# Reordering the dense pieces that fill the attention steps of a mix stage

### What is the reference?

```python
n = rms_norm_2(h, norm_g[i, 1])
(aq, ak, av, bq, bkc, bvc, bks, bvs, bkw, bvw, bgate,
 cq, ck, cv, ga, gb, gc) = split_cols(n @ w_in[i], IN_SPLITS)
...
ya = diff_attention(aq, ak, av, bias_a, lam, lam_init, diff_subln[i])
yb = nsa_attention(bq, bkc, bvc, bks, bvs, bkw, bvw, sigmoid(bgate),
                   bias_b, nsa_cmp_pos[i], nsa_cmp_w1[i], nsa_cmp_w2[i])
yc = swa_sink_attention(cq, ck, cv, bias_c, swa_sinks[i])
merged = (sigmoid(ga) * (ya @ w_branch[i, 0]) + sigmoid(gb) * (yb @ w_branch[i, 1])
          + sigmoid(gc) * (yc @ w_branch[i, 2]))
h = h + merged @ w_out[i]
```

### What was edited?

The order of the dense pieces in a mix stage, of their weight tiles and their banks is another. Before, q0, q1, hid0, kk, hid1, q2, hidT, q3 and cmp stand in steps 0 to 8, v in steps 8 and 9, and one piece a step from step 10. After, q0, q1, kk, hid0, hid1 and v stand in steps 0 to 6, two pieces a step, and from step 7 one piece a step: hidT, cmp, q2, q3, ck, g0, ya, g1, g2 and the rest as before. The two transposes of ya's halves, in two steps, become one piece in one step (step 18). The second part of b3 moves behind the last step.

```diff
--- before.py
+++ after.py
@@ -403,17 +403,14 @@
                 half = [slice(512 * h, 512 * h + 512) for h in range(2)]
                 t = [cols_tile(w[rows, :], 4, W_AV, 512) for rows in half]
                 t += [up_tile(w, W_BC)] + [up_tile(w, W_AQ + CW * j) for j in range(4)]
-                hidden = [up_tile(w1[v, 1024 * h:1024 * h + 1024, :], 0) for v in range(2) for h in range(2)]
-                t += [query_tile(w, W_BQ, j) for j in range(2)] + hidden[0:2]
+                t += [query_tile(w, W_BQ, j) for j in range(2)]
                 t += [(KD, CW, [(slice(P * j, P * j + P), kpn(w)[:, :, at:at + P]) for j, at in enumerate((W_BS, W_BW))])]
-                t += hidden[2:4] + [query_tile(w, W_CQ, j) for j in range(2)]
+                t += [up_tile(w1[v, 1024 * h:1024 * h + 1024, :], 0) for v in range(2) for h in range(2)]
                 t += [(4, 408, [(slice(P * j, P * j + P), kpn(w[rows, :])[:, :, at + P:at + 2 * P])
                                 for j, at in enumerate((W_BS, W_BW, W_CKV))]
                        + [(slice(384, 408), kpn(w[rows, :])[:, :, W_BG:W_BG + 24])]) for rows in half]
-                for name in ("g0", "g1", "ck", "g2", "b0", "b1", "g3", "g4", "g5", "b2", "b3", "b4", "b5"):
-                    if name == "ck":
-                        t += [cols_tile(w, KD, W_CKV, P)]
-                        continue
+                t += [query_tile(w, W_CQ, j) for j in range(2)] + [cols_tile(w, KD, W_CKV, P)]
+                for name in ("g0", "g1", "g2", "b0", "b1", "g3", "g4", "g5", "b2", "b3", "b4", "b5"):
                     br, c = divmod(int(name[1]), 2)
                     if name[0] == "g":
                         t += [cols_tile(w[rows, :], 4, W_G + D * br + FW * c, FW) for rows in half]
@@ -445,12 +442,12 @@
         KINDS = {"ws": 2, "k": 1, "hid": 2, "pair": 4, "b": 2, "": 1}
         GROUPS = [("av", "pair", (2, 3), 0, 1), ("bc", "ws", (0,), 0, 1)]
         GROUPS += [(name, "ws", (b,), 0, 1) for name, b in (("aq0", 1), ("aq1", 0), ("ak0", 1), ("ak1", 0), ("q0", 1),
-                                                            ("q1", 0))]
-        GROUPS += [("hid0", "hid", (1,), 1, 0), ("kk", "ws", (0,), 0, 1), ("hid1", "hid", (1,), 1, 0),
-                   ("q2", "ws", (0,), 0, 1), ("hidT", "", (1,), 0, 1), ("q3", "ws", (0,), 0, 1), ("cmp", "", (1,), 0, 1),
-                   ("v", "pair", (0, 1), 1, 1), ("g0", "pair", (0, 1), 1, 0), ("g1", "pair", (0, 1), 1, 0),
-                   ("ya0", "", (0,), 0, 1), ("ya1", "", (1,), 0, 1), ("ck", "k", (0,), 0, 1),
-                   ("g2", "pair", (0, 1), 1, 0), ("b0", "b", (0, 1), 0, 1), ("b1", "b", (0, 1), 0, 1)]
+                                                            ("q1", 0), ("kk", 1))]
+        GROUPS += [("hid0", "hid", (0,), 1, 0), ("hid1", "hid", (1,), 1, 0), ("v", "pair", (0, 1), 1, 1),
+                   ("hidT", "", (0,), 0, 1), ("cmp", "", (1,), 0, 1), ("q2", "ws", (0,), 0, 1), ("q3", "ws", (1,), 0, 1),
+                   ("ck", "k", (0,), 0, 1), ("g0", "pair", (0, 1), 1, 0), ("ya", "", (0, 1), 0, 2),
+                   ("g1", "pair", (0, 1), 1, 0), ("g2", "pair", (0, 1), 1, 0), ("b0", "b", (0, 1), 0, 1),
+                   ("b1", "b", (0, 1), 0, 1)]
         GROUPS += [(f"g{j}", "pair", (0, 1), 1, 0) for j in (3, 4, 5)]
         GROUPS += [(f"b{j}", "b", (2, 3) if j == 4 else (0, 1), 0, 1) for j in (2, 3, 4, 5)]
         TILES_IN = {"ws": 1, "k": 1, "hid": 2, "pair": 2, "b": 1, "": 0}
@@ -480,15 +477,13 @@
 
 
         PIECES = {}
-        for j, piece in enumerate(parts_in("q0", "q1", "hid0", "kk", "hid1", "q2", "hidT", "q3", "cmp")):
+        for j, piece in enumerate(parts_in("q0", "q1", "kk", "hid0", "hid1", "v")):
             PIECES.setdefault(j // 2, []).append(piece)
-        for j, piece in enumerate(parts_in("v")):
-            PIECES.setdefault(8 + j // 2, []).append(piece)
-        for j, piece in enumerate(parts_in("g0", "g1", "ya0", "ya1", "ck", "g2", "b0", "b1", "g3", "g4", "g5", "b2", "b3")):
-            PIECES.setdefault(10 + j, []).append(piece)
-        PIECES[STEPS] = parts_in("b4", "b5")
-        assert ("ya0", 0) in PIECES[YA_STEP]
-        assert sorted(PIECES) == list(range(STEPS - 1)) + [STEPS]
+        for j, piece in enumerate(parts_in("hidT", "cmp", "q2", "q3", "ck", "g0", "ya", "g1", "g2", "b0", "b1", "g3", "g4",
+                                           "g5", "b2", "b3", "b4", "b5")):
+            PIECES.setdefault(min(7 + j, STEPS), []).append(piece)
+        assert ("ya", 0) in PIECES[YA_STEP]
+        assert PIECES[STEPS][-4:] == parts_in("b4", "b5")
         BLOCKS_AT = {1: 0, 2: 1}
 
 
@@ -821,11 +816,11 @@
                             last = nc.scalar.activation(gB[:, t, :], up[t][:, 384:408], ACT.Sigmoid,
                                                         scale=rstd[:, t:t + 1])
                         last.then_inc(dense_act, 1)
-                    elif name in ("ya0", "ya1"):
-                        b = int(name[2])
-                        act.wait_ge(ya_turned, seen.next(ya_turned))
-                        nc.scalar.activation(yT_hi[:, 2 * b:2 * b + 2, :], up[b][:].rearrange("p (k n) -> p k n", k=2),
-                                             ACT.Copy, scale=subln[:, s[1]:s[1] + 1]).then_inc(ya_hi_ready, 1)
+                    elif name == "ya":
+                        for b in range(2):
+                            act.wait_ge(ya_turned, seen.next(ya_turned))
+                            nc.scalar.activation(yT_hi[:, 2 * b:2 * b + 2, :], up[b][:].rearrange("p (k n) -> p k n", k=2),
+                                                 ACT.Copy, scale=subln[:, s[1]:s[1] + 1]).then_inc(ya_hi_ready, 1)
                     elif name[0] == "g":
                         for t in range(NT):
                             last = nc.scalar.activation(gates_of[int(name[1])][:, t, :], up[t][:], ACT.Sigmoid,
@@ -1498,13 +1493,13 @@
                         dve.wait_ge(cmp_done, seen.next(cmp_done))
                         nc.vector.tensor_copy(kcT, up[BANKS[name][0]][:, 0:2 * NCMP])
                         nc.vector.tensor_copy(vc, up[BANKS[name][0]][0:NCMP, 128:256]).then_inc(dense_dve, 1)
-                    elif name in ("ya0", "ya1"):
-                        b = int(name[2])
-                        dve.wait_ge(ya_hi_ready, seen.next(ya_hi_ready))
-                        nc.vector.scalar_tensor_tensor(
-                            yT_lo[:, 2 * b:2 * b + 2, :], up[b][:].rearrange("p (k n) -> p k n", k=2),
-                            subln[:, s[1]:s[1] + 1], yT_hi[:, 2 * b:2 * b + 2, :].bitcast(F32), ALU.mult,
-                            ALU.subtract).then_inc(dense_dve, 1)
+                    elif name == "ya":
+                        for b in range(2):
+                            dve.wait_ge(ya_hi_ready, seen.next(ya_hi_ready))
+                            nc.vector.scalar_tensor_tensor(
+                                yT_lo[:, 2 * b:2 * b + 2, :], up[b][:].rearrange("p (k n) -> p k n", k=2),
+                                subln[:, s[1]:s[1] + 1], yT_hi[:, 2 * b:2 * b + 2, :].bitcast(F32), ALU.mult,
+                                ALU.subtract).then_inc(dense_dve, 1)
                     elif name[0] == "b":
                         merge(int(name[1]))
 
@@ -2063,7 +2058,7 @@
                         br = int(name[1]) // 2
                         if part == 0:
                             if br == 0:
-                                evicted("ya1")
+                                evicted("ya")
                             else:
                                 pe.wait_ge(olo_ready, olo_before + 4 * br)
                         yh, yl = (yB_hi, yB_lo) if br == 1 else (yT_hi, yT_lo)
@@ -2094,17 +2089,16 @@
                                                  hidT[:, 1, m, NCMP * g:NCMP * g + NCMP], w2[:, s[1], 1, m, :], start=m == 0,
                                                  stop=m == 1)
                         last.then_inc(cmp_done, 1)
-                    elif name in ("ya0", "ya1"):
-
-                        if name == "ya0":
-                            pe.wait_ge(ya_copied, seen.next(ya_copied))
-                            pe.wait_ge(ya_ready, seen.next(ya_ready))
-                        for k in range(2):
+                    elif name == "ya":
+
+                        pe.wait_ge(ya_copied, seen.next(ya_copied))
+                        pe.wait_ge(ya_ready, seen.next(ya_ready))
+                        for k in range(4):
                             for t in range(NT):
-                                at = P * (2 * int(name[2]) + k)
-                                last = pe.transpose(up[b][:, k * TOK + t * P:k * TOK + (t + 1) * P], YA[:, t, at:at + P],
-                                                    ident)
-                        last.then_inc(ya_turned, 1)
+                                last = pe.transpose(up[k // 2][:, (k % 2) * TOK + t * P:(k % 2) * TOK + (t + 1) * P],
```

(3 more changed lines are left out.)

### What did one profiled run look like?

How to read it: one execution, slowest core, us unless ns; L and a number is a source line. 1 busy time by engine, 2 the same in 40 slices (tenths; PEclk the granted TensorE clock), 3 DMA queues, 4 the chain that set the end, 5 groups by cost and what they waited for, 6 DMA issues and landing times.

```text
span 3501.2 us, 39804 instructions
## 1 busy us (share of the span) xinstructions
PE 3340.7 (95%) x16471; PEld 2776.9 (79%) x16471; DVE 1847.7 (53%) x2387; ACT 1565.8 (45%) x1918; POOL 143.6 (4%) x253
## 2 busy tenths in 40 slices
PE   8999999949999989999999999999999999999998
PEld 6898888837888878878888878886788788867886
DVE  5455455555455455454465454654554645544545
ACT  4344344424444444443344343465544534565444
POOL 0000000002000000000000000012100000122000
PEclk9999999969999999999899999999999999999999
DMA  6545555513555545555456545642455455633553
GB/s 211 191 158 180 182 186 186 170 60 97 184 180 192 180 149 176 186 176 185 147 161 202 171 158 189 186 134 97 141 187 186 162 183 178 172 100 113 187 190 109
DMA packets 323905, 576.24 MB, mean 165 GB/s; under 512 B 45258, under 2 KB 130353, under 8 KB 323597
## 3 DMA queue, kind: packets, MB, share of 16 engines
q1 hardware_dynamic: 321196, 566.71, 49.9%
q0 software_dynamic: 2384, 6.63, 0.7%
q10 hardware_dynamic: 144, 0.35, 0.0%
HBM read 571.53 MB, written 1.08 MB: 164 GB/s over the span
## 4 chain that ended last, share of the span: by engine, by line
PE 90%; DVE 5%; ACT 3%; issue 1%; DMA 0%; DVEq 0%; SPq 0%; ACTq 0%
PE up L1668 20%; PE up L1670 19%; PE up L1669 19%; PE acc L1668 8%; PE acc L1670 8%; PE acc L1669 8%; DVE w_lo L944 2%; ACT w_hi L564 2%; PE up L1943 1%; PE acc L1838 1%; PE up L2160 1%; DVE xT_lo L1056 1%; PE acc L1765 0%; ACT xT_hi L629 0%; PE acc L1845 0%
## 5 line engine op out<-in xcount | busy, mean ns | idle before, releaser
L944 DVE TENSOR_TENSOR w_lo<-raw,w_hi 128x2048 fp32r<-128x2048 f32 x543 | 1244.4, 2292 | 1352.9 <-ACT w_hi L564 1350.2
L564 ACT ACTIVATE w_hi<-raw 128x2048 fp32r<-128x2048 f32 x543 | 1040.7, 1917 | 1470.6 <-PE up L1670 1094.9
L1668 PE MATMUL up<-w_hi,xT_hi 128*128 128x512 f32 (+1 forms) x2500 | 989.8, 396 | 54.9 <-DVE xT_lo L1056 27.1
L1669 PE MATMUL up<-w_lo,xT_hi 128*128 128x512 f32 (+1 forms) x2500 | 979.1, 392 | 0.0
L1670 PE MATMUL up<-w_hi,xT_lo 128*128 128x512 f32 (+1 forms) x2500 | 979.0, 392 | 0.0
L1668 PEld LDWEIGHTS up<-w_hi,xT_hi 128*128 128x128 f32 x2500 | 474.2, 190 | 166.5 <-issue 49.5
L1670 PEld LDWEIGHTS up<-w_hi,xT_lo 128*128 128x128 f32 x2500 | 474.0, 190 | 98.6
L1669 PEld LDWEIGHTS up<-w_lo,xT_hi 128*128 128x128 f32 x2500 | 474.6, 190 | 94.2
L1668 PE MATMUL acc<-w_hi,ff_hi 128*128 128x512 f32 x1216 | 480.4, 395 | 3.5 <-DVE ff_lo L1075 3.5
L1670 PE MATMUL acc<-w_hi,ff_lo 128*128 128x512 f32 x1216 | 474.0, 390 | 0.0
L1669 PE MATMUL acc<-w_lo,ff_hi 128*128 128x512 f32 x1216 | 473.4, 389 | 0.0
(11 more groups left out here) (282 smaller groups left out, 2355.0 us busy)
## 6 DMA issues: line engine op xcount, KB each, us to landing
raw<-in_ffn_down SPq DMA_DIRECT2D x88, 1024.0 KB, 4.8
raw<-in_ffn_gate SPq DMA_DIRECT2D x80, 1024.0 KB, 5.1
raw<-in_ffn_up SPq DMA_DIRECT2D x80, 1024.0 KB, 5.1
raw<-in_ffn_wi SPq DMA_DIRECT2D x80, 1024.0 KB, 5.2
raw<-in_ffn_wo SPq DMA_DIRECT2D x44, 1024.0 KB, 4.9
raw<-in_w_in SPq DMA_DIRECT2D x38, 1024.0 KB, 5.1
raw<-in_conv_w_in SPq DMA_DIRECT2D x24, 1024.0 KB, 5.2
raw<-in_w_branch SPq DMA_DIRECT2D x12, 1024.0 KB, 5.0
```

The source lines that it names most:

```text
L564: nc.scalar.activation(w_hi[n % RING][:], raw[n % RING][:], ACT.Copy).then_inc(hi_ready, 1)
L944: nc.vector.tensor_tensor(w_lo[n % RING][:], raw[n % RING][:], w_hi[n % RING][:].bitcast(F32), ALU.subtract).then_inc(lo_ready, 1)
L1668: pe.matmul(ps, lh, rh, start=start, stop=False)
L1669: pe.matmul(ps, lh, rl, start=False, stop=False)
```

### What were the times without the change?

| | before |
|---|---|
| time, median of 3 runs (lowest to highest) | 3502.94 us (3500.63 to 3504.57) |
| profiled execution: time, span | 3502.94 us, 3501.2 us |
| TensorE busy | 3340.7 us, 95% of the span |
| VectorE, ScalarE, GpSimd busy | 1847.7, 1565.8, 143.6 us |
| mean granted TensorE clock | 0.978 |
| chain that ended last | PE 90%, DVE 5%, ACT 3%, issue 1% |

### Did it help?

New time over old: 1.0054, so slower.

| | before | after |
|---|---|---|
| median | 3503.18 us (3500.63 to 3504.57) | 3522.1 us (3521.03 to 3523.41) |
| ratio to before, 95% interval | 1 | 1.0054 (1.0039 to 1.0069) |
| span of the profiled execution | 3501.2 us | 3522.6 us |
| TensorE busy, the same 16471 matmuls | 3340.7 us | 3349.7 us |
| TensorE not busy (span less busy) | 160.5 us | 172.9 us |

The change made the kernel slower by 19 us. Of the 21.4 us between the two profiled spans, 12.4 us is more idle time of TensorE, and 9.0 us is more busy time for the same matmuls.

What follows compares the result with a forecast made beforehand. TensorE was taken to set the time, with only its idle time and the clock dips behind it able to move. Terms summed to -2.4 us per mix stage, about -5 us for two, giving 3498 us, range 3490 to 3506.

Steps and rivals of the forecast that it cites:

- The waits that were to go: Per mix stage: v for cmp's copies 1.8 us, hid0 for its blocks' low part 1.4, g0 for v's eviction 1.0; all 4.2 go.
- 1.2 us nmax wait of the two light steps: ya's transposes: putting them in one step may remove one light step and its 1.2 us nmax wait per stage.
- cmp waiting for hidT: Steps 7 and 8 of a mix stage: cmp will wait for hidT's copy, estimated 2.0 us, with a dip about the old size.
- The sum: Per mix stage: -4.2 + 2.0 + 1.0 - 1.2 = -2.4 us, with the clock about even.
- ya in one piece: ya's single step: ya waits for g0's sigmoids on both banks, and g1 for ya, another 1.0 us by estimate.
- The clock about even: Granted TensorE clock in each mix stage: the dip behind the old cmp wait goes, a similar one comes behind the new.
- The way to the other side that was named: Mix stages: light steps cause two or three 1.2 us nmax waits, ya exposes both evictions; 4 us more per stage, 3506 us.

### Why was the prediction wrong?

The prediction was 3498 us, in a range of 3490 to 3506: a small gain, most likely within 0.2%. Measured were 3522.1 us, 19 us slower. The main cause is the new order at the start of each mix stage. With it alone, and ya's handling as before, the kernel took 3516.5 us, 14.5 us over the kernel before (3502.0 us beside it). The ya piece adds the rest: the whole change took 3521.9 us beside that run. In both places a dense piece follows at once on the piece whose banks it takes, and that piece's eviction stands late in the order of ScalarE and VectorE. TensorE's waits show it: 3.6 us a stage where v waits for hid1, and 4.7 us where g1 waits for ya. The 14.5 us also hold a merge piece's longer wait at the end of the stage (1.4 us against 0.6), as the later pieces stand two steps later.

- **The waits that were to go did go: right.** v's 1.8 us for cmp, hid0's 1.4 us for its blocks and g0's 1.0 us for v, 4.2 us a stage, are absent from the changed kernel's trace, though g0 now waits 0.7 us for ck instead. Gone too is the 1.2 us nmax wait of the two light steps. TensorE idle time was the right thing to count.
- **cmp waiting for hidT, 2.0 us by estimate: right in kind.** It measured 1.2 us in the first stage and 0.2 in the second, and hidT itself waited another 1.2 us for v's eviction, which had no term.
- **v behind hid1: missed altogether.** The sum had no term for it. v takes the banks of hid0 and hid1, and it waited 3.6 us for hid1's gelu, which starts at 2297.7 us on a tile whose last matmul started at 2292.3. In between ScalarE waited 1.31 us for nmax, which VectorE worked out behind a low split of 2.29 us, and then did the exp, a weight split (1.89) and the table load for gelu (1.28). With a plain copy in gelu's place v waited 0.9 us, but hidT waited 2.0 us longer and the kernel was no faster. Two hid pairs in a row also outran their splits: a part of hid uses up a 1 MB tile in 2.7 us (its matmuls start from 2289.6 to 2292.3), the split into two parts takes 1.90 us on ScalarE and then 2.29 us on VectorE, and hid1's second part waited 1.1 us for its low part. Before, kk stood between the two hid pairs and q2 behind the second; TensorE waited for no gelu there, and 0.2 us for a low part.
- **ya in one piece, 1.0 us by estimate: the term that was most wrong in size.** g1 waited 4.7 us. Both banks of ya are needed by the next piece; its eviction is at the end of the step's list on ScalarE and VectorE, behind the tile split that follows g0 (1.91 and 2.29 us), the step's nmax and its exp. With nothing changed but that ya is evicted ahead of the step's exp and score work, the wait was 2.1 us. Before, ya stood in two pieces, one bank each, with ck between them and the next piece that wanted both banks.
- **The clock about even: wrong.** A stage's 1402 matmuls took 3.8 and 5.5 us more busy time than before, at a granted clock of 0.96 against 0.98. Each of the three new groups of waits (at v, at hidT and cmp, at g1) has a stretch at or near the half level in it or behind it. That is 9.0 of the 21.4 us between the two profiles; the added idle time is 12.4 us.
- **The way to the other side that was named: one half came, the other didn't.** It had the softmax pipeline starve on two light steps, by two or three nmax waits of 1.2 us, and ya expose both of its evictions, 4 us a stage more in all, which gave 3506 us. The changed kernel's trace has no nmax wait in the stage. ya's evictions were exposed, and cost nearly that much alone (4.7 us against the 1.0 counted). v's wait for hid1 is in neither half. That the light steps gave too little cover for the evictions of v and hidT is a reading of the trace; no run tested it by itself.

With q2 between hid1 and v, and ya evicted at the head of its step, the kernel took 3509.7 us, 12.1 us less than the changed kernel beside it: the two moves take back over half of the 19.8 us by which the changed kernel was over the one before there. Alone, the first gave no gain in the time (1.0063 times before, against 1.0054 and 1.0060 for the changed kernel) and the second a gain that isn't clear of the noise (1.0048). In the profiled stages they add up, 3.1 and 4.5 us a stage alone and 7.3 us together.

Some 8 us more is left over, and it is idle time: with both moves the two stages have 22.0 us of it, 14.0 before, while TensorE is busy for 527.4 us, 528.2 before. The waits are hidT's (2.3 us, for v's eviction), ya's (2.1 us), that of a merge piece at the end of the stage (1.4 us, against 0.6 us before), v's for q2, which now stands right ahead of it in one of its banks (1.3 us), and hid1's for its low part (1.2 us). What share each has in the time stays open.

The Trainium skill, page "PSUM — Partial Sum Buffer", section "Engine vs sequencer instructions", says that the queues of ScalarE and VectorE are strict FIFO. The trace agrees: hid1's gelu ran 5 us behind its input's last matmul with ScalarE busy or waiting on other entries of its list, and moving ya's eviction up that list alone took 2.6 us off a wait.

The page "ScalarE: Activation LUTs" of the Trainium skill, section "What ACT_TABLE_LOAD costs", puts a table load at about 1283 ns. The trace agrees, with 1283 ns as the mean of this stage's loads.

### What carries over to other kernels?

Before putting one piece behind another in the same PSUM banks, find the eviction of the first in the evicting engine's own order, and add up everything that stands ahead of it there: splits, table loads, the exp of that step with what it waits for. If that sum exceeds the work that TensorE has until the next piece, the difference is a stall, however idle the evicting engine is on average (ScalarE was busy 156 of 282 us here). And the gain of a stall taken away is what the next wait leaves of it. Gelu left out took 2.7 us off v's wait, and 2.0 us came back at hidT. q2 put ahead of v took the 3.6 us wait for hid1 away, and 2.4 us came back: 1.3 at v itself, which takes q2's bank too, and 1.1 at hidT. ya in two pieces with ck right behind took 4.7 us off g1, and 3.5 us came back at ck.

### What did the runs show that had not been expected?

In one execution of the changed kernel its two mix stages had the same idle time (14.5 and 14.6 us), the same 1402 matmuls, and took 283.2 and 279.3 us: busy 268.7 us at a clock of 0.96 and 264.7 us at 0.98. So with equal waits the half-rate stretches behind them come out 4 us longer or shorter, about as much as one of the waits is worth, and a single profiled stage doesn't resolve edits smaller than that.
